# Copying late weight blocks in 56 pieces of 512 KB instead of 14 copies of 2 MB

## The chip, the cores and the metric

The kernel runs on one core of a Trainium2 chip. The metric is the device time of one execution in microseconds: 4315.3 us, the median of three runs (4306.06 to 4321.14).

## The reference

One layer of a hybrid encoder over 1024 tokens of width 1024, in float32:

```python
def hybrid_layer(h, c, ...):
    mod = jax.nn.silu(c) @ w_ada + b_ada
    sh1, sc1, g1, sh2, sc2, g2 = jnp.split(mod, 6, axis=-1)
    n1 = modulate(h, norm1_g, sh1, sc1)
    proj = n1 @ w_in
    z, xbc, dtf, dtb, qkv, gate_ssd, gate_na = jnp.split(proj, IN_OFFSETS, axis=-1)
    y_ssd = ssd_branch(z, xbc, ...) @ w_ssd_br
    q, k, v = jnp.split(qkv, 3, axis=-1)
    y_na = neighbourhood_attention(q, k, v, na_rpb) @ w_na_br
    mixed = jax.nn.sigmoid(gate_ssd) * y_ssd + jax.nn.sigmoid(gate_na) * y_na
    h = h + g1[:, None, :] * (mixed @ w_out)
    n2 = modulate(h, norm2_g, sh2, sc2)
    h = h + g2[:, None, :] * peer(n2, peer_wq, peer_keys, peer_u, peer_v)
    return h
```

`peer` picks 16 experts for each of 8 heads and each token, gathers their rows of `peer_u` and `peer_v` (1024 numbers each) and sums them up. `w_in` has 8224 columns: 1024 for z, 2048 for x, B and C, 32 for the time steps, 3072 for queries, keys and values, 2048 for the gates.

## The kernel before

The kernel is written as four stages, each with one program per engine and its own semaphores. `stage_condition` makes the normed tokens `n1` (a high and a low part of each number, so that three products give float32 accuracy). `stage_front` multiplies them with most columns of `w_in`. `stage_ssd` runs a part of the scan, and `stage_tail` does the rest: attention, the later scan, the output, and the experts, whose rows GpSimd gathers all through the tail.

The change lies in `stage_front`, in the program of the SyncE queue (SP, lines 453 to 523). It has three parts, in this order:

- **The projection to x, B, C**: 16 blocks of 128 columns. For each block a load `w_x` of 512 KB (`load_x`, L457), split by ScalarE (L582, the high part) and VectorE (L681, the low part `w_x_lo`), used by 48 matmuls of TensorE (L846), evicted by ScalarE (`padded`, L620), convolved by VectorE. `w_x` has two buffers: SP waits until the split of an earlier block is done (`x_lo`) before it issues a load. Beside this GpSimd writes the table of relative biases, 17 copies of 256 KB (`rpb_scr`, L541), in two bursts with a wait after each.
- **Values and gates**: 28 items (a block of 512 columns by a tile of 128 tokens): 16 for the values, then 12 for z and the gates, two items to a block. The weights come in halves of 1 MB (`load_z`, L462, tile `w_z`, splits L588 and L688). After each item ScalarE evicts into one of four buffers `staged` (L650) and SP stores it (L502).
- **Queries and keys**: 16 blocks of 128 columns. SP issues in each round the load of `w_qk` (512 KB, L466), the store of an evicted block (`qk_row`, 512 KB, L512) and 1 MB of the adaLN weights (`adaB`, L472). ScalarE splits `w_qk` (L597) before it evicts (L669), VectorE makes the low part (L757), TensorE closes a round with four small products of the adaLN sums (L822). GpSimd loads, changes and stores the biases (L562, L569, L572) in the first two thirds of this part.

The tail needs 14 blocks of 1024 x 512 weights (2 MB each): gates, z, the two branch projections, the experts' query weights. `late_weights` lists them. `stage_front` copies them in DRAM into `kept_scr`, where the 4096 numbers that one partition needs lie behind each other:

```python
for i in range((b - 2 * RW) * LATE_BLOCKS // (XBC_BLOCKS - 2 * RW), (b + 1 - 2 * RW) * LATE_BLOCKS // (XBC_BLOCKS - 2 * RW)):
    sp.dma_start(kept_scr[i], weights[i]).then_inc(s_kept_w, 16)
```

With RW = 2, XBC_BLOCKS = 16 and LATE_BLOCKS = 14 that is one or two copies for each of the blocks 4 to 15, behind the block's load. All of SP's transfers go through one queue, and SP issues them strictly in the order of its program.

Of the kernel before, what the change touches and what calls it, by code (L numbers as in the profile page):

```python
# [22 lines left out]
KD = DM // P  # L23
# [6 lines left out]
XBC_BLOCKS = D_XBC // P  # L30
# [18 lines left out]
LATE_BLOCKS = 6 + 2 + 2 + QW // HALF  # L49
# [87 lines left out]
def late_weights(a, w_in):  # L137

    def columns(name, c):
        return a[name][0].rearrange("(k p) n -> p k n", p=P)[:, :, c * HALF:(c + 1) * HALF]  # L140

    gates = [w_in[:, :, COL_GATES + c * HALF:COL_GATES + (c + 1) * HALF] for c in range(4)]
    gates += [w_in[:, :, COL_Z + c * HALF:COL_Z + (c + 1) * HALF] for c in range(2)]
    return (gates + [columns("w_ssd_br", c) for c in range(2)] + [columns("w_na_br", c) for c in range(2)]
            + [columns("peer_wq", c) for c in range(QW // HALF)])
# [201 lines left out]
def stage_front(nc, a, opener, banks, sem, w_in, ident, ones, n1, cT, X, BT, CT, dt, dA, rpb_scr, zg_scr, v_scr, qk_scr, mod_scr, rpm_scr, kept_scr, ahead, ps_x0, x_order, split_room):  # L347
# [5 lines left out]
    RW, RS = 2, 2  # L353
# [16 lines left out]
    with ctx:  # L370
# [55 lines left out]
        s_kept_w = sem("b_keptw")  # L426
# [26 lines left out]
        with nc.Block() as block:  # L453
            @block.sync
            def _(sp):
                def load_x(b):
                    sp.dma_start(w_x[:, b % RW, :, :], w_in[:, :, COL_XBC + b * P:COL_XBC + (b + 1) * P]).then_inc(s_wx[b % RW], 16)  # L457

                def load_z(u):
                    n, half = divmod(u, 2)  # L460
                    c0 = GATE_BLOCKS[n][2]
                    sp.dma_start(w_z[:, half, :, :], w_in[:, half * KH:(half + 1) * KH, c0:c0 + HALF]).then_inc(s_wz[half], 16)  # L462

                def load_qk(b):
                    c0 = COL_QKV + b * P
                    sp.dma_start(w_qk[:, b % 2, :, :], w_in[:, :, c0:c0 + P]).then_inc(s_wqk[b % 2], 16)  # L466

                w_ada = a["w_ada"][0].rearrange("(k p) n -> p k n", p=P)

                def load_ada(b):  # L470
                    c0 = 2 * DM + b * AC
                    sp.dma_start(ada_rooms[b % RA][:, :, :], w_ada[:, :, c0:c0 + AC]).then_inc(s_ada[b % RA], 16)  # L472

                for b in range(RW, 2 * RW):
                    load_x(b)
                sp.dma_start(b_ada[:, :], a["b_ada"][0, 2 * DM:].rearrange("(r p) -> r p", p=P)).then_inc(s_modw, 16)
                load_z(0)
                load_z(1)
                weights = late_weights(a, w_in)
                for b in range(2 * RW, XBC_BLOCKS):  # L480
                    sp.wait_ge(x_lo, b)
                    load_x(b)
                    for i in range((b - 2 * RW) * LATE_BLOCKS // (XBC_BLOCKS - 2 * RW), (b + 1 - 2 * RW) * LATE_BLOCKS // (XBC_BLOCKS - 2 * RW)):
                        sp.dma_start(kept_scr[i], weights[i]).then_inc(s_kept_w, 16)

                for m, (n, t) in enumerate(items):
                    if n + 1 < CB and t in (0, 1):
                        sp.wait_ge(z_lo, n * KD + (t + 1) * KH)
                        load_z(2 * (n + 1) + t)
                    if n + 1 == CB and t == 0:  # L490
                        sp.wait_ge(z_lo, n * KD + KH)
                        load_qk(0)
                        load_qk(1)
                        sp.wait_ge(z_lo, n * KD + KD)
                        load_ada(0)
                    sp.wait_ge(z_act, m + 1)
                    what, half = GATE_BLOCKS[n][:2]
                    dst, src = zg_scr[what % 3, t * P:(t + 1) * P, half * HALF:(half + 1) * HALF], staged[:, m % STAGED, :]
                    if what == 3:
                        dst = v_scr[half * PAIRS // 2:(half + 1) * PAIRS // 2, :, t, :].rearrange("r q n -> q r n")  # L500
                        src = src.rearrange("q (r n) -> q r n", n=P)
                    sp.dma_start(dst, src).then_inc(s_st[m % STAGED], 16)  # L502

                sp.wait_ge(z_mm, len(items))
                for b in range(1, RA):
                    load_ada(b)
                for b in range(QK_BLOCKS):
                    if b + 2 < QK_BLOCKS:
                        sp.wait_ge(q_lo, b + 1)
                        load_qk(b + 2)  # L510
                    sp.wait_ge(q_row, b + 1)
                    sp.dma_start(qk_scr[b * P:(b + 1) * P, :], row[:, b % 2, :]).then_inc(s_row[b % 2], 16)  # L512
                    if b >= 1 and b - 1 + RA < QK_BLOCKS:
                        sp.wait_ge(ada_mm, b)
                        load_ada(b - 1 + RA)
                sp.wait_ge(rows_done, 1)
                sp.dma_start(mod_scr[2 * DM:].rearrange("(r p) -> r p", p=P), mod_rows[:, :]).then_inc(s_modw, 16)
                for r in range(STAGED):
                    sp.wait_ge(s_st[r], 16 * len(range(r, len(items), STAGED)))
                sp.wait_ge(s_modw, 32)  # L520
                for i in range(2):
                    sp.wait_ge(s_row[i], 16 * KD)
                sp.wait_ge(s_kept_w, 16 * LATE_BLOCKS)

            @block.gpsimd
            def _(pool):
# [2117 lines left out]
```

## Time and profile before

| | |
|---|---|
| median of three runs | 4315.3 us |
| the profiled execution | 4290.98 us |
| its span | 4289.2 us |
| granted TensorE clock, mean | 0.813 |
| busy: PE, DVE, ACT, POOL | 66%, 57%, 20%, 49% |
| mean transfer rate | 332 GB/s |
| `stage_front` | about 66 to 629 us |

The profile is of one execution. Busy time is an average over stages with different limits, so the share of one engine in the whole span doesn't tell what a stage waits for; the rows below are taken from the three parts of `stage_front`. Times in the rows count from the start of the span.

### The profile page before, as it was taken

The page shows a single profiled execution, that of the slowest core. Times are in us where ns is not written, and L with a number is a line of the kernel's source. Part 1 is how long each engine was busy: PE and PEld are TensorE (multiplying, and loading weights), DVE is VectorE, ACT ScalarE, POOL GpSimd, SP SyncE. Part 2 cuts the span into 40 slices and gives each one's busy share as a digit, 9 for nine tenths or more (in the row PEclk, how much of TensorE's full clock was granted, in tenths as well). Part 3 has the DMA queues.
Part 4 walks back from the last instruction along what each step waited for, and adds up shares of the span by engine and source line. Part 5 has one row for each costly group of instructions (what it writes and reads, how often), then busy time and mean ns, then how long its engine had stood idle before and what let it go on. Part 6 is the DMA issues. An engine that isn't in the chain of part 4 may idle for free.

```text
span 4289.2 us, 41484 instructions
## 1 busy us (share of the span) xinstructions
PE 2850.8 (66%) x14155; PEld 1464.9 (34%) x14155; DVE 2431.9 (57%) x5188; ACT 860.5 (20%) x2059; POOL 2121.5 (49%) x2149
## 2 busy tenths in 40 slices
PE   6899998997766686886565777365557752333334
PEld 5787776543333332333232323032223320000000
DVE  5442447338566565557555665676556666666651
ACT  4323122311233300214232011032220110000000
POOL 1100313025565555556555566665455666666665
PEclk9999999998878788997687888577778875656566
DMA  8945854559999899999988999999889999999998
GB/s 216 265 133 173 232 168 154 189 204 385 381 366 349 322 412 381 412 413 391 345 316 328 412 413 411 407 337 338 315 330 412 412 401 355 379 367 370 389 361 328
DMA packets 472128, 1422.97 MB, mean 332 GB/s; under 512 B 66120, under 2 KB 136752, under 8 KB 463984
## 3 DMA queue, kind: packets, MB, share of 16 engines
q0 software_dynamic: 298768, 1086.75, 67.0%
q1 hardware_dynamic: 173152, 333.58, 21.9%
q8 instruction: 115, 1.88, 0.2%
q14 instruction: 93, 0.76, 0.0%
HBM read 1359.46 MB, written 90.06 MB: 338 GB/s over the span
## 4 chain that ended last, share of the span: by engine, by line
DMA 17%; PE 17%; POOL 13%; issue 12%; another core or an unknown queue 10%; DVE 7%; ACT 2%; SPq 0%; ACTq 0%; DVEq 0%; POOLq 0%
DMA ring<-in_peer_u,idx 12%; POOL ring L2380 7%; POOL ring L2373 6%; PE ps_l L1714 5%; DMA ring<-in_peer_v,idxT 5%; PE acc L2604 3%; DVE ring L2558 3%; PE ps_l L1909 1%; PE ps_l L1933 1%; PE ps_l L1955 1%; PE ps_l L1792 1%; PE ps_l L1770 1%; PE ps_l L1942 1%; PE ps_l L1776 1%
## 5 line engine op out<-in xcount | busy, mean ns | idle before, releaser
L2558 DVE CUSTOM_DVE_ANT_0 ring<-ring,ps_n2F 128x1024 f32<-128x1024 f32 x1024 | 1233.3, 1218 | 748.6 <-DMA ring<-in_peer_u,idx 578.5
L2380 POOL DMA_INDIRECT ring<-in_peer_u,idx x1024 | 999.2, 976 | 868.5 <-DVE dots L2558 536.7
L2604 PE MATMUL acc<-ring,spread 128*32 128x512 f32 x4096 | 711.6, 818 | 855.0 <-DMA ring<-in_peer_v,idxT 651.3
L2373 POOL DMA_INDIRECT ring<-in_peer_v,idxT x1024 | 991.6, 968 | 529.8 <-issue 305.6
L1714 PE MATMUL ps_l<-lane 128*128 128x512 f32 x1856 | 855.2, 614 | 74.7 <-ACT lane L2037 25.5
L2604 PEld LDWEIGHTS acc<-ring,spread 128*32 128x32 f32 x4096 | 144.1, 134 | 1319.0 <-issue 1315.1
L1714 PEld LDWEIGHTS ps_l<-lane 128*128 128x128 f32 x1856 | 356.0, 197 | 544.5 <-issue 518.1
L2087 DVE CUSTOM_DVE_ANT_0 st<-ps_l,lane 128x512 f32<-128x512 f32 x96 | 66.2, 690 | 245.6 <-PE ps_l L1909 139.3
L1955 PE MATMUL ps_l<-ident,st 128*128 128x128 f32 x448 | 85.2, 322 | 170.6 <-ACT lane L1986 124.5
L562 POOL DMA_DIRECT2D bias<-rpb_scr x16 | 13.2, 831 | 317.2 <-PE ps_dt L846 274.5
L1909 PE MATMUL ps_l<-lane 128*128 128x512 f32 x192 | 135.5, 796 | 36.1 <-DVE nmax L2087 33.3
L1933 PE MATMUL ps_l<-lane 128*64 128x64 f32 (+1 forms) x1664 | 90.0, 251 | 63.7 <-issue 24.0
L1933 PEld LDWEIGHTS ps_l<-lane 128*64 128x64 f32 (+1 forms) x1664 | 70.5, 155 | 156.6 <-issue 68.9
L1955 PEld LDWEIGHTS ps_l<-ident,st 128*128 128x128 f32 x448 | 56.0, 161 | 195.3 <-issue 191.4
L1997 ACT ACTIVATE st<-st,nmax 128x512 f32<-128x512 f32 x128 | 92.0, 719 | 120.5 <-DVE nmax L2087 113.3
L2410 ACT ACTIVATE dots<-dots 128x32 f32<-128x32 f32 x32 | 7.3, 229 | 540.9 <-DVE dots L2558 371.3
L846 PE MATMUL ps_x<-n_hi,w_x_hi 128*128 128x512 f32 x256 | 103.6, 405 | 13.4 <-DVE w_x_lo L681 13.4
L846 PE MATMUL ps_x<-n_hi,w_qk_hi 128*128 128x512 f32 x256 | 103.9, 406 | 6.5 <-DVE w_qk_lo L757 6.5
L688 DVE TENSOR_TENSOR w_z_lo<-w_z,w_z_hi 128x512 fp32r<-128x512 f32 x64 | 40.7, 687 | 109.5 <-ACT w_z_hi L588 75.1
L846 PE MATMUL ps_x<-n_lo,w_qk_hi 128*128 128x512 f32 x256 | 102.3, 399 | 0.0
L846 PE MATMUL ps_x<-n_hi,w_qk_lo 128*128 128x512 f32 x256 | 102.2, 399 | 0.0
L846 PE MATMUL ps_x<-n_lo,w_x_hi 128*128 128x512 f32 x256 | 102.1, 399 | 0.0
(358 smaller groups left out, 4017.4 us busy)
## 6 DMA issues: line engine op xcount, KB each, us to landing
lane<-kept_scr SPq DMA_DIRECT2D x46, 2048.0 KB
w_z<-in_w_in SPq DMA_DIRECT2D x16, 1024.0 KB, 6.0
adaB<-in_w_ada SPq DMA_DIRECT2D x16, 1024.0 KB
ring<-in_peer_u,idx POOLq DMA_INDIRECT x1024
ring<-in_peer_v,idxT POOLq DMA_INDIRECT x1024
kept_scr<-in_w_in SPq DMA_DIRECT2D x6, 2048.0 KB
lane<-w_scr SPq DMA_DIRECT2D x6, 2048.0 KB
ada<-in_w_ada SPq DMA_DIRECT2D x8, 1024.0 KB, 19.4
```

The costliest lines, as they stand in the source:

```text
L846: last = nc.tensor.matmul(bank, stationary(left, k), moving(right, k), start=(k == 0 and n == 0), stop=(k == KD - 1 and n == 2))
L1714: last = nc.tensor.matmul(bank, inT[:, f % SETS, k, :], w[:, blk % RW, k, :], start=(k == 0), stop=(k == KD - 1))
L1770: nc.tensor.matmul(ps_a, masks[:, 2 + d, :], rhs[:, d, :, :].rearrange("p h n -> p (h n)"), start=(d == 0), stop=(d == 1))
L1909: nc.tensor.matmul(scores_bank(a_pass, u), qd[:, p % RP, i, :], kT[:, p % RP, k0:k0 + HALF], start=True, stop=True).then_inc(qk_done, 1)
L1933: last = nc.tensor.matmul(values_bank(a_pass, u)[side(hh), :], PT[keys, u % 2, b, side(hh)], V[keys, p % RP, tile, side(hh)], start=(j == ...
L1955: last = nc.tensor.transpose(turned[:, b * P:(b + 1) * P], probs[:, u % RS, c0:c0 + P], ident[:, :])
L1997: nc.scalar.activation(row[:, GRID_W:], row[:, GRID_W:], ACT.Exp, bias=least, scale=-1.0, accum_out=rsum[:, u % 4:u % 4 + 1]).then_inc(exp ...
L2087: nc.vector.tensor_tensor_reduce(out=probs[:, u % RS, GRID_W:], in0=scores_bank(a_pass, u), in1=bias[:, p % RP, s0:s0 + NA_KH, :].rearrang ...
L2373: pool.indirect_dma_start(v_rows[:, nv % RV, :], None, a["peer_v"][0], bass.IndirectOffsetOnAxis(ap=idxT[:, m % 2, col:col + 1], axis=0)). ...
L2380: pool.indirect_dma_start(u_rows[:, n % RU, :], None, a["peer_u"][0], bass.IndirectOffsetOnAxis(ap=idx[:, i % RI, j:j + 1], axis=0)).then_ ...
L2558: nc.vector.tensor_tensor_reduce(out=u_rows[:, n % RU, :], in0=u_rows[:, n % RU, :], in1=ps_n[:, :], scale=1.0, scalar=0.0, op0=ALU.mult, ...
L2604: last = nc.tensor.matmul(acc[q * QUAD:(q + 1) * QUAD, cols], spread[:, m % 2, c0:c0 + QUAD], v_rows[:, nv % RV, cols], start=(g == 0 and ...
```

## The change

The 14 copies become 56: each block of shape (128 partitions, 8, 512) is cut into four pieces of (128, 2, 512), 512 KB. Two pieces go behind each of the 12 loads in the projection (24 in all), one behind each of the first 20 stores of values and gates, and one at the end of each of the first 12 rounds of queries and keys. The bytes copied are the same, and the last wait counts 56 pieces.

```diff
@@ -477,11 +477,17 @@
                 weights = late_weights(a, w_in)
+                pieces = [(i, j) for i in range(LATE_BLOCKS) for j in range(KD // 2)]
+
+                def keep_pieces(n):
+                    for i, j in pieces[:n]:
+                        sp.dma_start(kept_scr[i, :, 2 * j:2 * j + 2, :], weights[i][:, 2 * j:2 * j + 2, :]).then_inc(s_kept_w, 16)
+                    del pieces[:n]
+
                 for b in range(2 * RW, XBC_BLOCKS):
                     sp.wait_ge(x_lo, b)
                     load_x(b)
-                    for i in range((b - 2 * RW) * LATE_BLOCKS // (XBC_BLOCKS - 2 * RW), (b + 1 - 2 * RW) * LATE_BLOCKS // (XBC_BLOCKS - 2 * RW)):
-                        sp.dma_start(kept_scr[i], weights[i]).then_inc(s_kept_w, 16)
+                    keep_pieces(2)
@@ -500,6 +506,8 @@
                     sp.dma_start(dst, src).then_inc(s_st[m % STAGED], 16)
+                    if m < 20:
+                        keep_pieces(1)
@@ -513,6 +521,8 @@
                         sp.wait_ge(ada_mm, b)
                         load_ada(b - 1 + RA)
+                    if b < 12:
+                        keep_pieces(1)
@@ -520,7 +530,8 @@
-                sp.wait_ge(s_kept_w, 16 * LATE_BLOCKS)
+                assert not pieces
+                sp.wait_ge(s_kept_w, 16 * LATE_BLOCKS * KD // 2)
```

Only SP's program moves. In the projection, from the loads ahead of block 4 on, it read before (a row is the line, the transfer's target and source, its shape, and a count):

```order
20 L457 DMA w_x<-in_w_in 128x8x128
21 L484 DMA kept_scr<-in_w_in 1024x1x512
22 L457 DMA w_x<-in_w_in 128x8x128
23 L484 DMA kept_scr<-in_w_in 1024x1x512
24 L457 DMA w_x<-in_w_in 128x8x128
25 L484 DMA kept_scr<-in_w_in 1024x1x512
```

and SP's queue at the same place reads now:

```order
20 L457 DMA w_x<-in_w_in 128x8x128
21 L484 DMA kept_scr<-in_w_in 128x2x512 x2
22 L457 DMA w_x<-in_w_in 128x8x128
23 L484 DMA kept_scr<-in_w_in 128x2x512 x2
24 L457 DMA w_x<-in_w_in 128x8x128
25 L484 DMA kept_scr<-in_w_in 128x2x512 x2
```

Between two loads there stand two pieces, 1 MB, where one copy of 2 MB stood.

In the queries and keys, SP's queue from its third load of `w_qk` on read before (`adaB` are the adaLN weights, `qk_row` the evicted block):

```order
77 L466 DMA w_qk<-in_w_in 128x8x128
78 L512 DMA qk_scr<-qk_row 128x1024
79 L466 DMA w_qk<-in_w_in 128x8x128
80 L512 DMA qk_scr<-qk_row 128x1024
81 L472 DMA adaB<-in_w_ada 128x8x256
82 L466 DMA w_qk<-in_w_in 128x8x128
83 L512 DMA qk_scr<-qk_row 128x1024
84 L472 DMA adaB<-in_w_ada 128x8x256
```

and SP's queue in the same rounds reads now:

```order
108 L466 DMA w_qk<-in_w_in 128x8x128
109 L520 DMA qk_scr<-qk_row 128x1024
110 L484 DMA kept_scr<-in_peer_wq 128x2x512
111 L466 DMA w_qk<-in_w_in 128x8x128
112 L520 DMA qk_scr<-qk_row 128x1024
113 L472 DMA adaB<-in_w_ada 128x8x256
114 L484 DMA kept_scr<-in_peer_wq 128x2x512
115 L466 DMA w_qk<-in_w_in 128x8x128
116 L520 DMA qk_scr<-qk_row 128x1024
117 L472 DMA adaB<-in_w_ada 128x8x256
118 L484 DMA kept_scr<-in_peer_wq 128x2x512
```

A piece stands ahead of each further load of `w_qk`, behind the store and the adaLN weights of the round.

## Rows read from the trace of the kernel before

**Rows 1.** TensorE's waits, 60 to 280 us: who waited for whom, us in total, times, longest
```profile
PE ps_x L846 <- DVE w_x_lo L681: 13.4, 1, 13.4
```

**Rows 2.** Timeline of ScalarE, projection: start us, us, instruction, idle before and its releaser
```profile
110.75 1.06 ACT L582 ACTIVATE w_x_hi<-w_x 128x1024 fp32r<-128x1024 f32 x1 [7.92 <-DMA w_x<-in_w_in]
...
124.74 1.03 ACT L620 ACTIVATE padded<-ps_x 128x1024 f32<-128x1024 f32 x1 [4.56 <-PE ps_x L846]
...
148.66 1.06 ACT L582 ACTIVATE w_x_hi<-w_x 128x1024 fp32r<-128x1024 f32 x1 [19.52 <-DMA w_x<-in_w_in]
...
165.05 1.03 ACT L620 ACTIVATE padded<-ps_x 128x1024 f32<-128x1024 f32 x1 [7.82 <-PE ps_x L846]
...
177.12 1.03 ACT L620 ACTIVATE padded<-ps_x 128x1024 f32<-128x1024 f32 x1 [8.14 <-PE ps_x L846]
```

**Rows 3.** Timeline of the SP queue, projection (us is the time to issue)
```profile
75.58 3.78 SPq L484 DMA_DIRECT2D kept_scr<-in_w_in  x1
94.42 10.38 SPq L457 DMA_DIRECT2D w_x<-in_w_in  x1
...
113.15 3.07 SPq L457 DMA_DIRECT2D w_x<-in_w_in  x1
```

**Rows 4.** Timeline of GpSimd, projection
```profile
72.96 6.98 POOL L541 DMA_DIRECT2D rpb_scr<-bias_pad  x9 [4.82 <-DMA bias_pad<-in_na_rpb]
...
117.76 6.08 POOL L541 DMA_DIRECT2D rpb_scr<-bias_pad  x8 [5.28 <-DMA bias_pad<-in_na_rpb]
150.44 0.16 POOL L544 MEMSET colmask<- 128x64 f32 x1 [26.60 <-DMA rpb_scr<-bias_pad]
```

**Rows 5.** Page of the DMA queues, 75 to 160 us in 40 slices
```profile
GB/s 373 101 73 73 135 128 90 79 83 88 87 85 91 95 101 304 379 357 241 362 384 330 224 108 154 147 110 120 113 103 112 116 114 140 328 282 300 367 365 299
```

**Rows 6.** The same page, 160 to 240 us in 40 slices
```profile
GB/s 339 368 356 259 369 390 331 301 330 283 238 272 391 390 166 223 78 354 397 303 238 375 408 258 32 104 368 410 401 28 0 91 369 407 402 42 15 223 408 381
```

**Rows 7.** TensorE's waits, 280 to 625 us
```profile
PE ps_x L846 <- DVE w_qk_lo L757: 6.5, 4, 2.8
PE ps_t L846 <- DVE w_z_lo L688: 0.5, 2, 0.3
PE ps_z L846 <- DVE w_z_lo L688: 0.4, 1, 0.4
```

**Rows 8.** Timelines of SP (first row) and ScalarE, gates
```profile
377.16 0.43 SPq L462 DMA_DIRECT2D w_z<-in_w_in  x1
...
381.76 0.60 ACT L650 ACTIVATE staged<-ps_dt 128x512 f32<-128x512 f32 x1 [2.50 <-PE ps_dt L846]
383.45 2.19 ACT L588 ACTIVATE w_z_hi<-w_z 128x512 fp32r<-128x512 f32 x4 [1.09 <-DMA w_z<-in_w_in]
```

**Rows 9.** Timeline of ScalarE, queries and keys
```profile
501.10 1.06 ACT L597 ACTIVATE w_qk_hi<-w_qk 128x1024 fp32r<-128x1024 f32 x1 [12.27 <-DMA w_qk<-in_w_in]
...
515.23 1.06 ACT L597 ACTIVATE w_qk_hi<-w_qk 128x1024 fp32r<-128x1024 f32 x1 [12.16 <-DMA w_qk<-in_w_in]
...
527.23 1.06 ACT L597 ACTIVATE w_qk_hi<-w_qk 128x1024 fp32r<-128x1024 f32 x1 [10.03 <-issue]
...
537.39 1.06 ACT L597 ACTIVATE w_qk_hi<-w_qk 128x1024 fp32r<-128x1024 f32 x1 [8.18 <-DMA w_qk<-in_w_in]
```

**Rows 10.** Timeline of TensorE, queries and keys: ends of rounds, and one wait
```profile
515.26 0.50 PE L822 MATMUL ps_z<-ones,adaB 128*128 128x1 f32 x4
...
517.66 0.50 PE L846 MATMUL ps_x<-n_hi,w_qk_hi 128*128 128x512 f32 x1 [1.90 <-DVE w_qk_lo L757]
...
530.50 0.50 PE L822 MATMUL ps_z<-ones,adaB 128*128 128x1 f32 x4
...
542.15 0.50 PE L822 MATMUL ps_z<-ones,adaB 128*128 128x1 f32 x4
```

**Rows 11.** Timeline of VectorE, queries and keys
```profile
528.38 1.23 DVE L757 TENSOR_TENSOR w_qk_lo<-w_qk,w_qk_hi 128x1024 fp32r<-128x1024 f32 x1 [4.74 <-ACT w_qk_hi L597]
```

**Rows 12.** Line 502, 0 to 625 us: the stores of values and gates, 256 KB each
```profile
DMA to landing us min/median/max: 2.2/2.3/5.9
```

**Rows 13.** Timeline of the SP queue, queries and keys
```profile
529.23 0.34 SPq L512 DMA_DIRECT2D qk_scr<-qk_row  x1
```

## The prediction

> **What bounds the kernel now.** I read four views in this order: the waits of TensorE (PE), the timelines of ScalarE (ACT), SyncE (SP) and GpSimd (POOL) over the same stretch, the page of the DMA queues, and the timelines again for the two later stages. The change touches only the stage that ends at 629 us, so what counts is when that stage ends; nothing behind it is edited, and the tail, bound by the gathers of GpSimd, should only be shifted.
>
> In the first 60 to 280 us TensorE waits once for data: 13.4 us, for the lower half of a split weight block [rows 1]. ACT's rows show the cause [rows 2]. It evicts block 4 at 124.74, and it can only split the next weight block at 148.66, after 19.52 us idle, because the load w_x has not landed. Block 6's eviction follows at 165.05 and block 7's at 177.12. A block takes 177.12 - 165.05 = 12.07 us; from block 4 to block 6 there should be 24.1 us and there are 40.3, so the stall costs 16.2 us: 13.4 of waiting and 2.8 of slower work behind it.
>
> Why was that load late? SP puts, for every block, one w_x load and behind it one or two copies of 2 MB into one queue. The load of 94.42 took 10.38 us only to be issued, and the late one went out at 113.15, behind two such copies [rows 3]. At the same time GpSimd writes the bias tables in two bursts: nine copies issued from 72.96, the next eight issued from 117.76, and its next work begins at 150.44, when the second burst has landed [rows 4]. The page of the queues for 75:160 [rows 5] shows what that means in 40 slices of 2.125 us: about 80 to 130 GB/s while a burst runs, 241 to 384 between them (slices 16 to 22), although the DMA engines are busy throughout. For 160:240, without bursts, slices reach 400 to 410 GB/s [rows 6].
>
> In the later parts PE waits little: 0.9 us in the values and gates (0.5 + 0.4) and 6.5 us in four waits in the queries and keys [rows 7]. That is the cover the change uses up.
>
> **The change, part 1: projection, 28 MB of copies become 12 MB.** The copies ahead of the decisive load shrink from two of 2.10 MB to two pairs of 1.05 MB. I count bytes from about 110.7, where the load before last has just landed (ACT splits at 110.75 [rows 2]). Before, the load of 113.15 had 2.10 + 0.52 + 2.10 + 0.52 = 5.24 MB to its end. From the slices [rows 5], about 4.2 MB move until 124 in all, of which I take off 0.4 MB for GpSimd (its eight copies of 262 KB in 32.7 us, 64 GB/s, for 6 us): 3.8 MB. The other 1.44 MB need until 148.6, that is 58 GB/s beside the burst. Now that load has 1.05 + 0.52 + 1.05 + 0.52 = 3.14 MB, so it lands at about 120, long before the PE needs it at 136.8 (124.74 + 12.07). The next load ends at 4.7 MB: 124 + 0.9/0.058 = 139.5, and is needed, with 2.3 us for its split, by 146.6. So the stall goes, and what is late next is this second load, with 7 us to spare. If instead a load can't land while a burst runs, it lands near 150.4, and 4 us plus 1 to 2 of slower work stay. Bounds: 16.2 us gained and 11 gained; if even the first load starves, nothing. I take 13.5 gained.
>
> **Part 2: values and gates, 20 pieces.** What is one piece worth? Where copies run alone, 524 KB at 408 GB/s is 1.3 us of all DMA engines [rows 6]; where queues are mixed (about 270 GB/s) 1.9 us. In the 16 items of the values the queue has idle time, and I count nothing. The last four pieces lie in the gates, one per item of 5.6 us. There the load issued at 377.16 lets ACT split at 383.45, 6.3 us later and 1.7 us after ACT's eviction of 381.76 [rows 8]. A load of the second half of a block has no slack: with 0.7 us for the first upper half and 0.6 for the lower one its first slice is ready some 3 us after that eviction, and PE reaches it half an item (2.8 us) after it. That is why the small waits are there. A piece ahead of such a load adds 1.3 us and 0.4 us for its issue. Two of the affected loads are second halves: 2 x 1.7 = 3.4 us lost. Bounds 0 and 6 (3 us each when the queue is full, since loads, stores and pieces then need 1.83 MB per item, 327 GB/s).
>
> **Part 3: queries and keys, 12 pieces.** Here the load of w_qk runs in a loop: ACT splits a block, evicts one, SP issues the store of 512 KB, the adaLN weights of 1 MB and the next w_qk, and ACT can split only when that has landed. ACT split at 501.10, 515.23, 527.23 and 537.39: the loop takes 14.1 us beside GpSimd's bias traffic and 10.2 without [rows 9]. PE needs 542.15 - 530.50 = 11.65 us for a block [rows 10]. So beside GpSimd the loop is the bound (PE stood 1.90 us before 517.66, and its marks 515.26 and 530.50 lie 15.24 apart, 3.6 more than a block), and later PE is. Each new piece stands behind the adaLN load and ahead of the next w_qk load: it lengthens the loop. The split of block 8 ends at 529.61 (528.38 + 1.23 [rows 11]); PE would take it at about 531.0, so there are 1.4 us of slack. Ahead of it stand 6 pieces: 6 x 1.3 to 6 x 1.9 = 7.8 to 11.4 us, less 1.4: PE reaches block 8 6.4 to 10.0 us later. From there the loop is 10.2 + 1.3 + 0.1 = 11.6 us, as long as a block of PE (up to 0.3 longer for the last 6 pieces: 0 to 1.8), so the slack that built up before no longer does, but little is lost either. A slower clock behind the stalls costs 0 to 1.6, as the extra 1.7 behind the wait of 1.90 shows. Sum 6.4 to 13.4; I take 9. The ends for the price itself: below, 0 (a piece hidden); above, the 2.3 us that a store of 256 KB needs to land [rows 12], taken as if nothing overlapped.
>
> The row for a fixed price per transfer: store, load and load were issued from 529.23 on [rows 13] and the last had landed by 537.39, 8.2 us for 2.10 MB, nearly all of it moving bytes. The Trainium skill (DMA: Bandwidth & Descriptors, the section on the anatomy of one DMA) fits about 2.0 us plus bytes over 436 GB/s to one transfer issued by GpSimd. By that rule, taken as serial, the three would need 10.8 us, which the trace contradicts with 8.2, and a piece would cost 3.2 us; part 3 alone would then lose about 29 us instead of 9.
>
> **The sum.** -13.5 + 3.4 + 9 = -1.1 us. The profiled execution took 4290.98 us (span 4289.2, 1.8 around it), which gives 4289.9. The median of the runs is 4315.3, 24.3 above; the same difference applied to it gives 4314.
>
> **Rivals.**
> A, the stall stays. For it: both late w_x loads were released within 2 us of a burst's end (110.75, 148.66), as if one DMA engine starved until then. Against it: 3.8 MB moved in between, and the decisive load now has only 3.14 MB to go. Then 0 + 3.4 + 9 = +12.4: 4328.
> B, slower: pieces pay a fixed price in the w_qk loop. Priced at 3.0 us (2.3 for a store of 256 KB and 0.65 for the other 256 KB), 12 pieces make 36 us, less the slack of 9 that PE has by the last block (1.4 + 7 x (11.65 - 10.2), some of it eaten by the last loops): +27. With 6 in part 2 and -13.5 in part 1 the sum is +19.5: 4335. It decides from the point where a piece adds over 1.45 us to the loop, since from there PE waits on every block. Against it: the 8.2 us above.
> C, the pieces hide. The DMA queue idles about 2.7 us in each uncontended loop, between the landing at 537.39 and the store of the next round, and if the piece finds such a place, the loop stays under 11.65. Then part 3 costs 2, part 2 nothing and part 1 brings 16.2: -14: 4301. Against it: the piece is issued next to the adaLN load, not in the gap.
>
> **How the numbers follow.** Forecast 0.52, A 0.12, B 0.17, C 0.13, 0.06 for something not seen, split evenly. A measurement of this kernel can tell about 0.3% (13 us) from no change. The forecast and half of A and of C lie within it: same 0.52 + 0.06 + 0.05 = 0.63; faster 0.08 + 0.06 = 0.14; slower 0.17 + 0.06 = 0.23. The forecast's own range, with bounds 11 to 16.2, 0 to 6 and 6.4 to 13.4, is -9.8 to +8.4: 4305 to 4324. The range for 8 in 10 reaches to C's edge and over A: 4300 to 4333.
>
> **What would show it.** Right: no wait of PE for w_x_lo over 5 us before 280, and the projection ends 11 to 16 us earlier; the splits of w_qk 15 to 16 us apart beside GpSimd and 11.5 to 12 after, PE waiting 10 to 15 us in all for w_qk_lo; two waits of 1 to 2 us for w_z_lo near the seventeenth to twentieth item. Wrong: a wait of 10 us or more left at 137 (A), the loop at over 13 us in its quiet part (B), or still at 10.3 (C). If the stage ends as I say and the total is still off by over 10 us, the tail isn't just shifted, and the sum is wrong in what it leaves out.

## The result, and the profile after

The changed kernel is slower, by little but clear of the noise: 4324.6 us against 4314.9, medians of 22 runs each. The ratio is 1.0029 with a 95% interval of 1.0016 to 1.0041 (12.5 us; the two medians by themselves differ by 9.7). That is inside the range of 4300 to 4333 but not the "no change" that was forecast: the interval excludes it, on the slow side.

The profiled execution of the changed kernel has a span of 4318.2 us, 29 more than before. Single executions of either kernel spread over 35 to 36 us, so 29 is not the size of the effect. What can be read from one profile is `stage_front`. It ends when TensorE starts the next stage, and with it three boundaries give three parts: the first load of `w_x`, ScalarE's first eviction of values, and its last eviction of gates. These are the four rows of before (SP, ScalarE twice, TensorE):

```profile
65.96 1.00 SPq L457 DMA_DIRECT2D w_x<-in_w_in  x2
...
278.92 0.60 ACT L650 ACTIVATE staged<-ps_z 128x512 f32<-128x512 f32 x1 [0.17 <-ACT CT L633]
...
428.40 0.60 ACT L650 ACTIVATE staged<-ps_dt 128x512 f32<-128x512 f32 x1 [4.05 <-PE ps_dt L846]
...
629.47 0.77 PE L1093 MATMUL ps_a<-dA,upto 128*128 128x128 f32 x2 [4.34 <-PEq L97]
```

and the same four of the changed kernel (its line numbers are 11 higher behind the change):

```profile
67.09 1.00 SPq L457 DMA_DIRECT2D w_x<-in_w_in  x2
...
265.73 0.60 ACT L661 ACTIVATE staged<-ps_z 128x512 f32<-128x512 f32 x1 [0.17 <-ACT CT L644]
...
424.94 0.60 ACT L661 ACTIVATE staged<-ps_dt 128x512 f32<-128x512 f32 x1 [4.05 <-PE ps_dt L857]
...
639.43 0.77 PE L1104 MATMUL ps_a<-dA,upto 128*128 128x128 f32 x2 [4.37 <-PEq L97]
```

| part, us | before | after | difference |
|---|---|---|---|
| start of the projection | 65.96 | 67.09 | +1.1 (ahead of the change) |
| projection | 212.96 | 198.64 | -14.3 |
| values and gates | 149.48 | 159.21 | +9.7 |
| queries and keys | 201.07 | 214.49 | +13.4 |
| end of the stage | 629.47 | 639.43 | +10.0 |

The stage ends 10.0 us later, 8.8 of them inside the three parts. The parts come from one profile each and scatter: seven kernels below, this one among them, have the same program for the projection, and it took 197.6 to 201.5 us. TensorE's waits in the changed kernel, first for 60 to 290 us and then for 280 to 640, show where:

```profile
PE ps_x L857 <- DVE w_x_lo L692: 1.6, 1, 1.6
...
PE ps_x L857 <- DVE w_qk_lo L768: 16.6, 8, 4.8
PE ps_a L1104 <- PEq L97: 4.4, 1, 4.4
PE ps_t L857 <- DVE w_z_lo L699: 3.6, 1, 3.6
PE ps_z L857 <- DVE w_z_lo L699: 3.5, 2, 3.2
```

The 13.4 us of [rows 1] are down to 1.6. The waits of [rows 7] grew from 6.5 to 16.6 and from 0.9 to 7.1. Waiting went from 20.8 to 25.3 us, while the three parts together lengthened by 8.8; most of the rest is that the same work took longer (TensorE was busy for 537.9 us of the three parts before and 542.0 after). In the windows of the three parts its mean granted clock was 0.97, 1.00 and 0.98 of full speed before and 1.00, 0.98 and 0.96 after: lower where there are more waits.

In the projection the decisive load (issued at 113.09 now, at 113.15 before) is split at 130.17 without a wait, and the next one is late. ScalarE's two splits and GpSimd's second burst, changed kernel:

```profile
130.17 1.05 ACT L593 ACTIVATE w_x_hi<-w_x 128x1024 fp32r<-128x1024 f32 x1
149.99 1.06 ACT L593 ACTIVATE w_x_hi<-w_x 128x1024 fp32r<-128x1024 f32 x1 [9.07 <-DMA w_x<-in_w_in]
...
116.51 6.09 POOL L552 DMA_DIRECT2D rpb_scr<-bias_pad  x8 [4.63 <-DMA bias_pad<-in_na_rpb]
148.42 0.16 POOL L555 MEMSET colmask<- 128x64 f32 x1 [25.81 <-DMA rpb_scr<-bias_pad]
```

### The profile page after: what moved, and what is told of

It is laid out like the page before. It is cut to its first block, busy times and chain, and to the rows that moved or that the text cites. A ratio compares the mean times of both kernels' runs of the same rounds, so it can differ in the third digit from the quotient of the medians.

```text
span 4318.2 us, 41526 instructions
## 1 busy us (share of the span) xinstructions
PE 2868.3 (66%) x14155; PEld 1473.8 (34%) x14155; DVE 2433.3 (56%) x5188; ACT 860.3 (20%) x2059; POOL 2127.1 (49%) x2149
## 4 chain that ended last, share of the span: by engine, by line
PE 18%; DMA 15%; POOL 14%; issue 13%; another core or an unknown queue 11%; DVE 5%; ACT 2%; ACTq 0%; DVEq 0%; POOLq 0%
DMA ring<-in_peer_u,idx 10%; POOL ring L2391 7%; POOL ring L2384 7%; PE ps_l L1725 6%; DMA ring<-in_peer_v,idxT 5%; PE acc L2615 4%; DVE ring L2569 2%; PE ps_l L1920 2%; PE ps_l L1944 1%; PE ps_l L1966 1%; PE ps_l L1803 1%; PE ps_l L1781 1%; PE ps_l L1953 1%; ACT lane L1988 1%
## 5 line engine op out<-in xcount | busy, mean ns | idle before, releaser
L1725 PE MATMUL ps_l<-lane 128*128 128x512 f32 x1856 | 867.6, 622 | 79.8 <-issue 28.0
L2098 DVE CUSTOM_DVE_ANT_0 st<-ps_l,lane 128x512 f32<-128x512 f32 x96 | 66.3, 690 | 256.3 <-PE ps_l L1920 192.0
L573 POOL DMA_DIRECT2D bias<-rpb_scr x16 | 13.2, 835 | 316.6 <-PE ps_dt L857 275.5
L1920 PE MATMUL ps_l<-lane 128*128 128x512 f32 x192 | 140.5, 824 | 33.2 <-DVE nmax L2098 32.9
L857 PE MATMUL ps_x<-n_hi,w_qk_hi 128*128 128x512 f32 x256 | 105.1, 410 | 16.7 <-DVE w_qk_lo L768 16.6
L2432 ACT ACTIVATE spread<-ps_turn 32x32 f32<-32x32 f32 x128 | 27.7, 216 | 374.9 <-remote 322.5
```

Of the source, the lines that this page charges most:

```text
L857: last = nc.tensor.matmul(bank, stationary(left, k), moving(right, k), start=(k == 0 and n == 0), stop=(k == KD - 1 and n == 2))
L1725: last = nc.tensor.matmul(bank, inT[:, f % SETS, k, :], w[:, blk % RW, k, :], start=(k == 0), stop=(k == KD - 1))
L1920: nc.tensor.matmul(scores_bank(a_pass, u), qd[:, p % RP, i, :], kT[:, p % RP, k0:k0 + HALF], start=True, stop=True).then_inc(qk_done, 1)
L2098: nc.vector.tensor_tensor_reduce(out=probs[:, u % RS, GRID_W:], in0=scores_bank(a_pass, u), in1=bias[:, p % RP, s0:s0 + NA_KH, :].rearrang ...
```

## The gates: with a piece ahead of each load, the queue falls behind the items

ScalarE's timeline of the gates, changed kernel (compare the two ScalarE rows of [rows 8]):

```profile
351.31 0.60 ACT L661 ACTIVATE staged<-ps_z 128x512 f32<-128x512 f32 x1 [5.00 <-PE ps_z L857]
355.40 2.19 ACT L599 ACTIVATE w_z_hi<-w_z 128x512 fp32r<-128x512 f32 x4 [3.48 <-DMA w_z<-in_w_in]
357.50 0.57 ACT L661 ACTIVATE staged<-ps_t 128x512 f32<-128x512 f32 x1
362.11 2.19 ACT L599 ACTIVATE w_z_hi<-w_z 128x512 fp32r<-128x512 f32 x4 [4.04 <-DMA w_z<-in_w_in]
368.23 0.60 ACT L661 ACTIVATE staged<-ps_t 128x512 f32<-128x512 f32 x1 [3.92 <-PE ps_t L857]
```

The loads for these two splits were issued at 347.35 and 352.93:

```profile
347.35 0.62 SPq L462 DMA_DIRECT2D w_z<-in_w_in  x1
351.94 0.34 SPq L508 DMA_DIRECT2D zg_scr<-staged  x1
352.32 0.56 SPq L484 DMA_DIRECT2D kept_scr<-in_peer_wq  x1
352.93 0.63 SPq L462 DMA_DIRECT2D w_z<-in_w_in  x1
```

They took 8.0 and 9.2 us to the split, where the one of [rows 8] took 6.3. The second one was issued while the first was still in the queue (it landed at 355.40): between the two landings lie 6.7 us for 1.83 MB of store, piece and load, 273 GB/s. That is more than the 5.6 us of an item, so delay adds up. From 357.50 to 368.23 two evictions are 10.7 us apart instead of 5.6 or 6.0; the other second half shows the same (373.83 to 384.36, 10.5 instead of 6.3). Five pieces, not four, stand directly ahead of a load of the gates, since the one of the last item of the values does too (issued at 346.74). TensorE's timeline has the two waits behind it:

```profile
363.58 0.58 PE L857 MATMUL ps_t<-w_z_hi,n_hi 128*128 128x512 f32 x1 [3.60 <-DVE w_z_lo L699]
...
379.79 0.50 PE L857 MATMUL ps_z<-w_z_hi,n_hi 128*128 128x512 f32 x1 [3.19 <-DVE w_z_lo L699]
```

## The queries and keys: the loop of w_qk is longer than a block

ScalarE's splits of `w_qk` in the changed kernel, in the quiet part without GpSimd's traffic (compare [rows 9]), and under them one more split of the kernel before:

```profile
534.01 1.06 ACT L608 ACTIVATE w_qk_hi<-w_qk 128x1024 fp32r<-128x1024 f32 x1 [10.03 <-issue]
545.90 1.06 ACT L608 ACTIVATE w_qk_hi<-w_qk 128x1024 fp32r<-128x1024 f32 x1 [9.92 <-DMA w_qk<-in_w_in]
558.14 1.06 ACT L608 ACTIVATE w_qk_hi<-w_qk 128x1024 fp32r<-128x1024 f32 x1 [10.26 <-DMA w_qk<-in_w_in]
570.17 1.06 ACT L608 ACTIVATE w_qk_hi<-w_qk 128x1024 fp32r<-128x1024 f32 x1 [10.06 <-DMA w_qk<-in_w_in]
...
568.33 1.06 ACT L597 ACTIVATE w_qk_hi<-w_qk 128x1024 fp32r<-128x1024 f32 x1 [8.32 <-DMA w_qk<-in_w_in]
```

The mean of these three rounds is 12.05 us, against 10.31 for three rounds before the change (537.39 to 568.33): a piece costs 1.74 us there, 301 GB/s, and the loop is longer than TensorE's 11.65 us for a block.

Beside GpSimd's bias traffic the first five rounds with a piece took 76.0 us instead of 66.3. These are their ends, the first row of the kernel before (its other end, 515.23, is in [rows 9]):

```profile
448.94 1.06 ACT L597 ACTIVATE w_qk_hi<-w_qk 128x1024 fp32r<-128x1024 f32 x1 [19.00 <-DMA w_qk<-in_w_in]
...
446.03 1.06 ACT L608 ACTIVATE w_qk_hi<-w_qk 128x1024 fp32r<-128x1024 f32 x1 [19.54 <-DMA w_qk<-in_w_in]
522.01 1.06 ACT L608 ACTIVATE w_qk_hi<-w_qk 128x1024 fp32r<-128x1024 f32 x1 [14.88 <-issue]
```

The sixth round took 12.0 us in both kernels, so the six pieces ahead of block 8 lengthened the loop by 9.7 us. TensorE's rows show what this did to it: the end of the round ahead of block 8 (in the kernel before it is 530.50, [rows 10]), and the two waits that follow:

```profile
537.21 0.50 PE L833 MATMUL ps_z<-ones,adaB 128*128 128x1 f32 x4
...
585.81 0.50 PE L857 MATMUL ps_x<-n_hi,w_qk_hi 128*128 128x512 f32 x1 [1.40 <-DVE w_qk_lo L768]
...
610.62 0.50 PE L857 MATMUL ps_x<-n_hi,w_qk_hi 128*128 128x512 f32 x1 [1.09 <-DVE w_qk_lo L768]
```

Counted from the start of the part, that end comes at 112.3 us instead of 102.1, 10.2 later. The other 3.2 us of the 13.4 are lost behind it. TensorE's waits are 4.84 us at 492, 3.07 at 509 and 1.84 at 524, all ahead of block 8, then 1.40 at 586 and 1.09 at 611. The last two follow on two rounds of the loop that took 13.2 and 12.9 us.

## Experiments

The chips differ (the kernel before took 4281 us on one and 4311 to 4318 on others), so each ratio is taken against the kernel before on the same chip. The parts are read from each kernel's profile by the same four rows. An interval that holds 1 means that the total can't be told from the kernel before; apart from the changed kernel, only e4, e8 and e10 are clear of it, all three on the fast side.

| kernel | projection | values, gates | queries, keys | stage ends | ratio to before (95%) |
|---|---|---|---|---|---|
| before | 212.96 | 149.48 | 201.07 | 629.5 | |
| after | 198.64 | 159.21 | 214.49 | 639.4 | 1.0029 (1.0016 to 1.0041) |
| e1 pieces in the old places | 211.26 | 149.63 | 201.17 | 628.8 | 1.0017 (0.9995 to 1.0038) |
| e2 none in queries and keys | 198.50 | 159.34 | 200.25 | 624.6 | 0.9988 (0.9969 to 1.0008) |
| e3 none in the gates | 199.30 | 149.18 | 213.85 | 628.6 | 0.9996 (0.9973 to 1.0020) |
| e4 none in either | 200.83 | 149.75 | 201.51 | 618.6 | 0.9973 (0.9952 to 0.9993) |
| e5 behind the load | 199.08 | 155.01 | 203.06 | 624.2 | 0.9987 (0.9966 to 1.0009) |
| e6 pieces of 256 KB | 197.64 | 161.24 | 208.86 | 634.5 | one run |
| e7 two of 256 KB | 201.45 | 159.55 | 216.80 | 644.6 | one run |
| e8 none beside the bursts | 196.79 | 148.87 | 201.17 | 613.6 | 0.9966 (0.9949 to 0.9983) |
| e9 table copies one by one | 196.80 | 160.79 | 214.17 | 638.8 | one run |
| e10 e8 and e9 | 196.78 | 148.89 | 203.99 | 615.7 | 0.9971 (0.9953 to 0.9989) |

**e1: the pieces where the copies stood.**

```diff
-                    keep_pieces(2)
+                    keep_pieces(4 * ((b + 1 - 2 * RW) * LATE_BLOCKS // (XBC_BLOCKS - 2 * RW) - (b - 2 * RW) * LATE_BLOCKS // (XBC_BLOCKS - 2 * RW)))
-                    if m < 20:
-                        keep_pieces(1)
-                    if b < 12:
-                        keep_pieces(1)
```

> All 56 pieces of 512 KB stand where the 14 copies stood (four for each), none in the later parts. Theory (only the bytes ahead of a load count, not the size of a transfer): as before the change, a wait of TensorE for w_x_lo of 12 to 15 us near 137 us, no added waits in gates and in queries and keys, total as before within 0.2%. Rival (smaller transfers by themselves let the loads pass sooner, or cost a fixed price each): that wait under 5 us, or the projection over 5 us longer than before.

TensorE's wait is back (its waits, 60 to 650 us):

```profile
PE ps_x L853 <- DVE w_x_lo L688: 12.7, 1, 12.7
```

The stage ends within 0.7 us of before. Cutting copies is worth nothing and costs nothing that shows here; their places do it.

**e2, e3 and e4: the places one at a time.** e2 moves the 12 pieces of queries and keys into the values, e3 the last two of the values and the four of the gates into earlier values, e4 both:

```diff
# e2
-                    if m < 20:
-                        keep_pieces(1)
+                    if m < 20:
+                        keep_pieces(2 if m < 12 else 1)
-                    if b < 12:
-                        keep_pieces(1)
# e3
-                    if m < 20:
-                        keep_pieces(1)
+                    if m < 14:
+                        keep_pieces(2 if m < 6 else 1)
# e4
-                    if m < 20:
-                        keep_pieces(1)
+                    if m < 14:
+                        keep_pieces(3 if m < 4 else 2)
-                    if b < 12:
-                        keep_pieces(1)
```

> The changed kernel with the 12 pieces of queries and keys moved into the values (two behind each of the first 12 stores there); gates keep their four. Theory (the pieces of that part cost 13.4 us, since each lies ahead of a w_qk load): the loop of w_qk is back at 10.3 us in its quiet part, the stage of projections ends 12 to 14 us earlier than in the changed kernel, near 626, which is 3 to 4 us before the kernel before; total 0.1% under before. Rival (the loop was late because it entered the part shifted against GpSimd's bias traffic): the loop beside GpSimd stays at 15 to 17 us and under half of the 13.4 us comes back.

> The changed kernel with the pieces of the last two values items and of the four gates items moved into the earlier values; queries and keys keep their 12. Theory (those pieces queue ahead of w_z loads of 1 MB; they cost 9.7 us): the wait for w_z_lo is back under 1 us and the part from the first to the last eviction takes 149.5 us as before the change instead of 159.2; the stage ends near 630, level with before. Rival (the slower part is due to the pieces in the values): it stays over 155 us.

> 24 pieces in the projection, 32 behind the first 14 stores of the values, none in gates or queries and keys. Theory: both losses go, the gain of 14.3 us in the projection stays, the stage ends at 615 to 617 against 629.5 before, total 0.25 to 0.35% under before (4300 to 4305 where before is 4315). Rival (more traffic in the values delays the stores or the w_z loads there, or the tail gives the time back): the part of the values gets over 3 us longer, or the stage ends early and the total is within 0.1% of before.

In e2 the queries and keys take 200.25 us, in e3 the gates give back all of their 9.7, and in e4 both parts are as before while the projection keeps 12.1 us of its gain. The three add up: the losses are separate, each lies in the part in which its pieces stand, and 32 pieces in the values cost nothing (149.75 against 149.48 us). e2 also shows that a shifted start isn't the cause: it enters the queries and keys at 424.3, as the changed kernel does, and has none of the loss. e4's stage ended at 618.6 where 615 to 617 was expected. Its projection took 2.2 us more than the changed kernel's, with the same program and a wait for `w_x_lo` of 2.2 us instead of 1.6; that is within the scatter of this part. Its total is 0.27% under the kernel before, as expected.

**e5: the same rounds, another place in the queue.** A piece goes directly behind the round's load of `w_z` or `w_qk`:

```diff
                         load_z(2 * (n + 1) + t)
+                        keep_pieces(1 if m < 20 else 0)
...
-                    if m < 20:
-                        keep_pieces(1)
+                    if m < 16 and not (n + 1 < CB and t in (0, 1)):
+                        keep_pieces(1)
...
                         load_qk(b + 2)
+                        keep_pieces(1 if b < 12 else 0)
...
-                    if b < 12:
-                        keep_pieces(1)
```

> The changed kernel with the same pieces in the same rounds, but in gates and in queries and keys each is issued directly behind the round's load (w_z, w_qk) instead of ahead of the next one. Theory (the place in the queue costs, not the bytes: between a landing of w_qk and the next store the queue idles over 2 us): the quiet loop of w_qk is 10.3 to 10.8 us instead of 12.05, beside GpSimd it is 14 to 15.5, TensorE's waits for w_qk_lo fall from 16.6 to under 10 us, the stage ends 7 to 14 us earlier than in the changed kernel. Rival (bytes count wherever they stand): quiet loop 11.8 or more, the stage ends within 3 us of the changed kernel.

SP's queue and ScalarE's splits in a quiet round of e5:

```profile
545.10 0.43 SPq L472 DMA_DIRECT2D adaB<-in_w_ada  x1
545.58 1.04 SPq L466 DMA_DIRECT2D w_qk<-in_w_in  x1
546.66 1.85 SPq L484 DMA_DIRECT2D kept_scr<-in_peer_wq  x1
...
553.08 1.06 ACT L608 ACTIVATE w_qk_hi<-w_qk 128x1024 fp32r<-128x1024 f32 x1 [8.39 <-DMA w_qk<-in_w_in]
...
563.54 1.06 ACT L608 ACTIVATE w_qk_hi<-w_qk 128x1024 fp32r<-128x1024 f32 x1 [8.48 <-DMA w_qk<-in_w_in]
```

The split comes 8.4 us after the eviction, close to the 8.2 of [rows 9], and the loop is 10.46 us. The 12 pieces cost 2.0 us instead of 13.4, in the same rounds and with the same bytes. So it is the place in the queue: behind the load the piece moves while ScalarE and VectorE split, and SP issues nothing else between 546.66 and the next store at 555.08. The stage ends 15.2 us ahead of the changed kernel's, a little more than the 7 to 14 expected.

In the gates the loss falls only from 9.7 to 5.5. One of the two waits is gone, the other stays (3.2 us), and there the edit does not do what it does elsewhere: the piece behind the last store of the values still stands ahead of the first load of the gates, and a second one now stands behind it (SP's queue, e5):

```profile
347.18 0.56 SPq L484 DMA_DIRECT2D kept_scr<-in_w_na_br  x1
347.78 0.61 SPq L462 DMA_DIRECT2D w_z<-in_w_in  x1
348.44 0.56 SPq L484 DMA_DIRECT2D kept_scr<-in_peer_wq  x1
```

The next load, a second half, has both ahead of it and landed 10.1 us after its issue, against 9.2 in the changed kernel. So e5 shows the worth of the place for the queries and keys; for the gates it leaves it open.

**e6 and e7: what a piece costs.** e6 issues pieces of 256 KB in queries and keys and moves the other halves into the values; e7 issues two of 256 KB where one of 512 KB stood:

```diff
-                pieces = [(i, j) for i in range(LATE_BLOCKS) for j in range(KD // 2)]
+                units = [(i, k) for i in range(LATE_BLOCKS) for k in range(KD)]
...
                     if b < 12:
-                        keep_pieces(1)
+                        keep_pieces(1, size=1)      # e6; e7: keep_pieces(2, size=1)
```

> The changed kernel with pieces of 256 KB in the 12 rounds of queries and keys, the other halves in the values as six more pieces of 512 KB. The quiet loop of w_qk was 10.3 us without a piece and 12.05 with one of 512 KB. Theory (price by bytes, 1.74 us for 512 KB): 11.2 us. Rival (a price per transfer, of which bytes are a small part): over 11.6 us.

> The changed kernel with two pieces of 256 KB instead of one of 512 KB in each of the 12 rounds of queries and keys; same bytes, twice the transfers. Theory (price by bytes): quiet loop 12.0 to 12.3 us as in the changed kernel. Rival (fixed price per transfer, f): 12.05 + f, over 12.6 us.

ScalarE's splits of blocks 8 and 11, first e6, then e7:

```profile
530.14 1.06 ACT L611 ACTIVATE w_qk_hi<-w_qk 128x1024 fp32r<-128x1024 f32 x1 [9.63 <-issue]
564.10 1.06 ACT L611 ACTIVATE w_qk_hi<-w_qk 128x1024 fp32r<-128x1024 f32 x1 [9.42 <-DMA w_qk<-in_w_in]
...
536.23 1.06 ACT L611 ACTIVATE w_qk_hi<-w_qk 128x1024 fp32r<-128x1024 f32 x1 [10.06 <-issue]
573.15 1.06 ACT L611 ACTIVATE w_qk_hi<-w_qk 128x1024 fp32r<-128x1024 f32 x1 [10.38 <-DMA w_qk<-in_w_in]
```

Over these three rounds the loop took 11.3 us in e6 and 12.3 in e7, where the changed kernel took 12.05 (534.01 to 570.17). e6 lies just above the 11.2 expected by bytes and under the 11.6 of its rival; e7 is at the upper end of its 12.0 to 12.3. Against 10.3 that is 1.0 for 256 KB, 1.7 for 512 KB and 2.0 for twice 256 KB: mostly bytes, with about 0.3 us for each transfer. Single rounds differ by up to 0.5 us, so the 0.3 is rough. A price of 3 us for a transfer is ruled out, and so is 1.3 us for a piece of 512 KB.

**e8: no pieces beside GpSimd's bursts.** As e4, and in the projection:

```diff
-                    keep_pieces(2)
+                    keep_pieces(3 if b >= 4 * RW else 0)
```

> 32 pieces in the values as in the kernel without pieces in gates and queries and keys; in the projection none behind the loads of blocks 4 to 7, which fall beside GpSimd's bursts, and three behind each of blocks 8 to 15. Theory (a load waits for the bytes ahead of it in its queue, slowly beside a burst): the load issued near 122 lands well before the burst ends, the wait of 1.6 us for w_x_lo goes, the stage ends 1.5 to 3 us before that kernel's, at 613 to 615. Rival (a load issued during a burst lands only with the burst's end, near 148 to 150, whatever stands ahead of it): its split stays at 149 to 150 and the wait stays.

It has the lowest ratio here, 0.34% under the kernel before (its interval overlaps those of e4 and e10), its stage ends at 613.6 as expected, and its projection has no wait of TensorE for `w_x_lo`. But the reason given for that failed. No piece is queued ahead of the load issued at 122.29, and still it is split only at 147.13, after 6.58 us of waiting, and GpSimd's second burst ended at 145.70 (SP, ScalarE, GpSimd):

```profile
122.29 0.37 SPq L457 DMA_DIRECT2D w_x<-in_w_in  x1
...
147.13 1.06 ACT L591 ACTIVATE w_x_hi<-w_x 128x1024 fp32r<-128x1024 f32 x1 [6.58 <-DMA w_x<-in_w_in]
...
145.70 0.16 POOL L553 MEMSET colmask<- 128x64 f32 x1 [25.52 <-DMA rpb_scr<-bias_pad]
```

It landed 24.8 us after its issue. The first burst shows the same: the load issued at 75.95, with no copy ahead of it either, is split at 110.47, when that burst ends (110.30). The wait went because the second burst ended 2.7 us earlier than in the changed kernel (its copies were issued from 113.79, not 116.51, and took 31.9 us in both), not because the load got through.

**e9 and e10: GpSimd's table copies one at a time.**

```diff
                         pool.dma_start(rpb_scr[:, r0 + r, :, :], skewed).then_inc(s_padw, 16)
+                        pool.wait_ge(s_padw, 16 * (r0 + r + 1))
```

> The changed kernel, but GpSimd waits for each of its 17 table copies before it issues the next, instead of after nine and after eight. Theory (a w_x load issued beside a burst hardly moves while GpSimd's backlog of copies is queued, and lands with the end of the burst): with no backlog there are gaps of 1 to 3 us after each table copy, the load issued near 122 lands within 15 us, the wait of 1.6 us for w_x_lo goes; the tables are done later, near 160 to 190, where nobody waits for them. Rival (the slow transfers themselves hold the load up, queued or not, by the same total): the split stays within 3 us of the end of the eighth copy after 116, and the wait stays or grows.

> The kernel with no pieces behind the loads of blocks 4 to 7 and 32 in the values, and GpSimd's table copies one at a time. Theory: TensorE has no wait left in the projection in that kernel (the projection took 196.8 us), so the table copies are off its path and the stage ends within 1.5 us of that kernel's 613.6; total 0.3% under before, as it. Rival (the bursts also slow the first blocks through the splits): the projection is over 2 us shorter.

ScalarE's splits and SP's load in e9, which has the changed kernel's pieces:

```profile
122.63 0.37 SPq L457 DMA_DIRECT2D w_x<-in_w_in  x1
...
130.15 1.04 ACT L594 ACTIVATE w_x_hi<-w_x 128x1024 fp32r<-128x1024 f32 x1
140.78 1.05 ACT L594 ACTIVATE w_x_hi<-w_x 128x1024 fp32r<-128x1024 f32 x1
152.85 1.06 ACT L594 ACTIVATE w_x_hi<-w_x 128x1024 fp32r<-128x1024 f32 x1
```

From the first table copy on no split waits for its load any more, although two pieces stand ahead of each and the table copies now go on until 181. The load issued at 122.63 landed 6.4 us later, where e8's of 122.29 needed 24.8. The projection takes 196.8 us, as in e8 where TensorE doesn't wait. So it is the backlog of table copies that holds a load up until the burst ends. e10 joins both edits: its projection is the same (196.78) and its total, 0.9971, can't be told from e8's. Its stage ends 2.1 us after e8's where 1.5 was the most expected, since its queries and keys took 203.99 us instead of 201.17; what lengthened them is not shown.

## Why the prediction was wrong

The prediction named the right three places, and the direction of each. The sum of -1.1 us was wrong because two of its terms, the prices of the pieces in parts 2 and 3, were too small, both in one direction. In the first term the size came out, but not by the working that led to it. With the start of the projection at +1.1:

- **Part 1, taken as -13.5: -14.3.** Right in size, in part by luck: 13.5 is the middle between two accounts of the next load, and the agreement is closer than the scatter of this part. That the decisive load comes through was right, and what was "late next" was named rightly too, but its working failed: that load should have landed at 139.5 with 7 us to spare, and it was split at 149.99, with a wait of 1.6 us left. Dividing bytes by 58 GB/s does not describe it; e8 shows the same load held up with no copy ahead of it, and e9 shows it through once the backlog is gone. The other end that the prediction gave ("it lands near 150.4") is what happened, at a smaller loss, 1.6 us of waiting instead of 4, as the burst itself ended 2 us earlier (148.42 against 150.44).
- **Part 2, taken as +3.4 with bounds 0 and 6: +9.7.** The failed step is "a piece ahead of such a load adds 1.3 us and 0.4 us for its issue". The two places were right (second halves, two waits), but the waits are 3.6 and 3.2 us, and each of the two intervals between evictions grew by 4.3 to 5.1 us. The step took 1.3 us from a stretch in which copies run alone at 408 GB/s [rows 6], and it treated each load by itself; with 6.7 us of transfers per item of 5.6, a load inherits the delay of the one ahead. The prediction had that very comparison ("1.83 MB per item, 327 GB/s") and used it for a bound of 3 us, not for the value. It also counted four pieces in the gates, where five stand ahead of a load.
- **Part 3, taken as +9 with bounds 6.4 and 13.4: +13.4.** The step of 7.8 to 11.4 us for the first six pieces holds (9.7). Two steps behind it failed. The first is "less 1.4": the slack at block 8 covered nothing, since TensorE's waits lie at the blocks ahead of it (4.84, 3.07 and 1.84 us), and it reached block 8 10.2 us later, where 6.4 to 10.0 was said. The second is the quiet loop of "10.2 + 1.3 + 0.1 = 11.6 us, as long as a block of PE". It is 12.05, so TensorE's slack shrinks by 0.4 us in each round instead of staying, and it waits in later rounds as well: 3.2 us were lost there, where 0 to 1.8 was said. Part of that comes from two rounds of 13.2 and 12.9 us, each about 1 us longer than its neighbours from a cause that stays open. e6 and e7 give the price of a piece: 1.7 us for 512 KB instead of 1.3. The prediction's own sign for this part, 10 to 15 us of waiting for `w_qk_lo`, was passed as well (16.6).
- **The rivals.** A failed in its outcome: the stall went. What spoke for it, loads released only at a burst's end, is what e8 shows for loads issued beside a burst; the decisive load was issued 3.4 us ahead of the second burst's copies (113.09 and 116.51), with less ahead of it than before. C failed as the change stands, but e5 shows its mechanism at work once the piece is put where the queue is idle, behind the load. B had the outcome, slower with the loop of `w_qk` longer than a block once a piece adds over 1.45 us, but not its price, 1.7 us instead of 3.0, and TensorE did not wait on every block. Its reason, a large fixed price, is excluded by e7 with about 0.3 us for a transfer. The Trainium skill (DMA: Bandwidth & Descriptors, the section on the anatomy of one DMA) fits 2.0 us plus bytes over 436 GB/s to one transfer issued by GpSimd. Taken as serial on SP's queue that fit would be far off here: the 2.0 us would be paid for each transfer, and e6 and e7 show about 0.3.
- **The tail** was only shifted, as far as the runs can tell: the stage's end moved by +10.0 in the changed kernel, -10.8 in e4 and -15.9 in e8, and the ratios stand for +12.5, -11.6 and -14.7 us with intervals of 5 to 9 us to each side. A change of the tail smaller than that is not excluded.

With the measured terms, the start included, +1.1 - 14.3 + 9.7 + 13.4 = +9.9, the stage's later end follows, and with it the result. The forecast's mistake in judgement was to price the pieces of parts 2 and 3 at or near the best rate that the trace shows, so that both errors had the same sign.

## What to carry to other kernels

A background copy is priced by what it puts ahead of the next load that someone waits for, at the rate that this stretch of the queue really moves, not at the best rate of the trace. Issue it directly behind the load, where the queue idles while the load is being used (2.0 us lost instead of 13.4 in the queries and keys), or in a part with true slack (32 pieces in the values cost nothing). Before spreading work evenly over several parts, compare for each the loop of the load with the time of the engine it feeds: 10.3 against 11.65 us leaves room for 1.3 us, not for 1.7.

## What was not expected of the hardware

A load of 512 KB that is issued beside a backlog of eight or nine slow table copies (256 KB each, about 64 GB/s together) was held up until the backlog ended, even with no copy ahead of it in its own queue: issued at 122.29, split at 147.13 (e8). With the same copies issued one at a time, each 5.5 to 7.4 us, splits no longer waited (e9). The traces don't show which of the engines or queues holds it up; that stays open. In the changed kernel two rounds of the `w_qk` loop, near 583 and 608 us, were about 1 us longer than their neighbours. Such a round also occurs without any piece (589.41 to 600.95 in the kernel before, 11.5 us), and its cause stays open.
